# Idle products for TensorE and a newly drawn instruction order in a two-layer hybrid decoder

**Profiler page.** How to read it: one execution, slowest core, us unless ns; L and a number is a source line. 1 busy time by engine, 2 the same in 40 slices (tenths; PEclk the granted TensorE clock), 3 DMA queues, 4 the chain that set the end, 5 groups by cost and what they waited for, 6 DMA issues and landing times.

```text
span 1753.1 us, 25333 instructions; the slowest of 8 cores (1740.8 to 1753.1 us)
## 1 busy us (share of the span) xinstructions
PE 1643.5 (94%) x10140; PEld 773.5 (44%) x10140; DVE 1064.8 (61%) x1976; ACT 806.5 (46%) x1224; POOL 622.9 (36%) x840
## 2 busy tenths in 40 slices
PE   3887888999999999899999999999999999999998
PEld 1343434454444444354544444445444444444443
DVE  2797547876744346778776546778664344655555
ACT  1656733435568664233445663343557775211110
POOL 3487843533324222234343552353332423100000
PEclk9998689999999999999999999999999999999999
DMA  8500897316363039840471829822636402674433
GB/s 154 80 1 1 187 169 102 49 25 96 47 123 60 15 46 215 109 60 9 64 96 16 155 37 194 118 32 42 97 49 121 73 1 48 152 125 73 72 49 108
DMA packets 123476, 143.28 MB, mean 82 GB/s; under 512 B 9168, under 2 KB 91616, under 8 KB 123360
## 3 DMA queue, kind: packets, MB, share of 16 engines
q0 software_dynamic: 100912, 99.07, 41.3%
q1 hardware_dynamic: 22448, 42.60, 7.7%
HBM read 223.95 MB, written 16.78 MB: 137 GB/s over the span
## 4 chain that ended last, share of the span: by engine, by line
PE 80%; DMA 6%; DVE 6%; POOL 4%; ACT 3%; issue 1%; SPq 0%; DVEq 0%; ACTq 0%; POOLq 0%
PE ps L2080 30%; PE ps L2060 16%; PE ps L1086 14%; PE ps L1977 7%; PE ps L1833 4%; PE ps L1878 3%; DMA s_ring<-ffn_w_down 2%; PE ps L1441 2%; DMA s_x<-w_in 1%; DMA s_mix<-w_in 1%; DMA s_wx<-w_in 1%; DVE s_hT L1078 1%; DVE s_hT L2000 1%; PE ps L2043 1%; PE ps L1069 0%
## 5 line engine op out<-in xcount | busy, mean ns | idle before, releaser
L2080 PE MATMUL ps<-s_hT,s_ring 128*128 128x512 bf16 x2816 | 667.5, 380 | 6.4 <-DVE s_sg L2115 1.9
L2080 PEld LDWEIGHTS ps<-s_hT,s_ring 128*128 128x128 bf16 x2816 | 261.4, 98 | 304.6 <-issue 13.3
L2060 PE MATMUL ps<-s_act,s_ring 128*128 128x512 bf16 x1408 | 334.5, 379 | 4.1 <-DVE s_act L2121 1.6
L2131 DVE TENSOR_TENSOR s_x<-s_x,ps 128x512 f32<-128x512 f32 x384 | 254.6, 683 | 76.6 <-PE ps L2060 74.5
L2106 ACT ACTIVATE s_sg<-ps 128x512 f32<-128x512 f32 x176 | 104.9, 597 | 348.1 <-PE ps L2080 341.3
L2115 DVE SCALAR_TENSOR_TENSOR s_sg<-s_sg,ps 128x512 f32<-128x512 f32 x176 | 120.6, 685 | 191.3 <-ACT s_sg L2106 190.5
L2060 PEld LDWEIGHTS ps<-s_act,s_ring 128*128 128x128 bf16 x1408 | 130.1, 98 | 156.6 <-issue 8.2
L1086 PE MATMUL ps<-s_hT,s_x 128*128 128x512 bf16 x768 | 181.9, 386 | 6.7 <-DMA s_x<-w_in 6.7
L2121 DVE SCALAR_TENSOR_TENSOR s_act<-s_sg,ps 128x512 bf16<-128x512 f32 x176 | 120.5, 685 | 64.1 <-PE ps L2080 62.9
L1086 PEld LDWEIGHTS ps<-s_hT,s_x 128*128 128x128 bf16 x768 | 75.0, 99 | 97.4 <-DVE s_hT L1078 7.0
L1850 ACT ACTIVATE s_pt<-ps,s_cF 128x1024 bf16<-128x1024 f32 (+3 forms) x110 | 94.0, 876 | 34.5 <-PE ps L1833 34.4
(11 more groups left out here) (290 smaller groups left out, 2362.7 us busy)
## 6 DMA issues: line engine op xcount, KB each, us to landing
s_ring<-ffn_w_gate POOLq DMA_DIRECT2D x20, 1024.0 KB, 16.9
s_ring<-ffn_w_up POOLq DMA_DIRECT2D x20, 1024.0 KB, 13.5
s_ring<-ffn_w_down POOLq DMA_DIRECT2D x20, 1024.0 KB, 11.3
s_x<-w_in POOLq DMA_DIRECT2D x12, 1024.0 KB, 19.1
s_x<-xT SPq DMA_DIRECT2D x8, 1024.0 KB, 15.3
xspill<-s_x SPq DMA_DIRECT2D x8, 1024.0 KB, 12.1
s_x<-xspill SPq DMA_DIRECT2D x8, 1024.0 KB, 12.3
out<-s_x SPq DMA_DIRECT2D x32, 256.0 KB, 3.4
```

The costliest lines, as they stand in the source:

```text
L2060: i = e.run(e.matmul(ps[:, k, :], wd[:, jb, c * 128:(c + 1) * 128], actr[:, a % NACT, :], start=(jb == 0), stop=(jb == n - 1)))
L2080: i = e.run(e.matmul(ps[:, k, :], wt[:, c, jb * 128:(jb + 1) * 128], hT[:, S // 2, s, c, :], start=c == 0, stop=c == 7))
L2131: e.run(e.tensor_tensor(x, x, ps[:, e.bank('dn', f, g, S, c), :], ALU.add)).then_inc(*e.mark('xa', f, g, S, c))
```

**Starting point.**

| | before |
|---|---|
| time, median of 3 runs | 1756.18 us (1752.66 to 1758.08) |
| profiled execution, its own time | 1754.61 us |
| span of its slowest core (core 1) | 1753.1 us |
| spans of all cores | 1740.8 to 1753.1 us |
| TensorE busy | 1643.5 us (94%) |
| VectorE / ScalarE / GpSimd busy | 61% / 46% / 36% |
| mean granted TensorE clock, core 1 | 0.974 |
| chain that ended last, TensorE's share | 80% |

**Reference program.**

```python
for i in range(DEPTH):                       # 2 layers
    h = rms_norm(x, norm1_w[i])
    pa, pb, pc, pd = jnp.split(h @ w_in[i], IN_SPLITS, axis=-1)
    ya = gmlp_mixer(pa, ...)                 # chunked gating, chunks of 128
    yb = ssd_mixer(pb, ...)                  # Mamba-2 scan, 4 heads, state 128
    yc = pool_mixer(pc, ...)                 # trailing means over 2, 4, 8, 16
    yd = diff_attn_mixer(pd, ...)            # 4 heads, causal, ALiBi
    x = x + jnp.concatenate([ya, yb, yc, yd], axis=-1) @ w_out[i]
    h = rms_norm(x, norm2_w[i])
    x = x + (silu(h @ ffn_w_gate[i]) * (h @ ffn_w_up[i])) @ ffn_w_down[i]
```

**Patch.** It has three parts. A new stream `pe_idle` of rank 2 puts 850 products of a 128x128 tile of ones with itself on TensorE, each at a place where in the rehearsal nothing of rank 0 or 1 can start. Each writes the first 128 columns of a PSUM bank whose content has been read (`borrow` picks it and waits for the readers of its last owner, but doesn't become the owner); nothing reads the result. The jolts of the order are drawn from six seeds in place of one: the first draws all, each further one redraws about 8% of them. And a stream may ask for a head start in urgency (`hurry`), which is zero everywhere here.

```diff
+    def borrow(self, key, banks):
+        self.takes.append((key, banks, 1, None))
+        return banks[0]
...
-SEED, SHAKE = 48, 3.0
+SEEDS = (8614, 9174, 8445, 1235, 6304, 88)
+SHAKE, AGAIN = 3.0, 0.08
...
+def shaken(parts, seeds):
+    keys = [(e, k, n) for e in ENGS for k, segs in enumerate(parts[e]) for n in range(len(segs))]
+    jolt = {}
+    for i, seed in enumerate(seeds):
+        draws = np.random.RandomState(seed).uniform(0.0, 1.0, (2, len(keys)))
+        for j, key in enumerate(keys):
+            if i == 0 or draws[1, j] < AGAIN:
+                jolt[key] = SHAKE * (2.0 * draws[0, j] - 1.0)
+    return jolt
...
-        urge[x] = (r[0], n) if isinstance(r, tuple) else (0, -way[x] + r + jolt[x])
+        urge[x] = (r[0], n) if isinstance(r, tuple) else (0, -way[x] + r - parts[e][k][n]['haste'] + jolt[x])
...
-                    holder[q] = key
+                    if freed is not None:
+                        holder[q] = key
...
+HASTE = (0.0, 0.0, 0.0, 0.0)
+IDLERS = 850
...
+    def pe_idle(e):
+        e.wait_ge(*e.at('ones', 0))
+        e.wait_ge(*e.at('hT', 0, 0, 7))
+        for n in range(IDLERS):
+            k = e.borrow(('idle', n), FB)
+            for w in e.given('idle', n):
+                e.wait_ge(*w)
+            e.run(e.matmul(ps[:, k, 0:128], onesb, onesb))
+            yield
...
-               (0, pe_c), (0, pe_d), (0, pe_dn), ((1,), pe_ffn)],
+               (0, pe_c), (0, pe_d), (0, pe_dn), ((1,), pe_ffn), ((2,), pe_idle)],
```

More of the change, by code:

```diff
@@ L71, in __init__ @@
         self.name = name
-        self.pend, self.steps, self.takes, self.hints = [], [], [], []
+        self.pend, self.steps, self.takes, self.hints, self.haste = [], [], [], [], 0.0
     def at(self, *key):
@@ L95, in take, with hurry @@
         return banks[0]
+    def borrow(self, key, banks):
+        self.takes.append((key, banks, 1, None))
+        return banks[0]
     def bank(self, *key):
         return 0
+    def hurry(self, us):
+        self.haste = us
     def run(self, step):
@@ L198, in take, with borrow @@
         return self.plan.bank[key]
+    def borrow(self, key, banks):
+        return self.plan.bank[key]
     def bank(self, *key):
@@ L203, in room_for, with hurry @@
     def room_for(self, sem, v):
+        pass
+    def hurry(self, us):
         pass
@@ L247, in segments, with urgency @@
         outer = [w for s in r.steps for w in s.waits if w[0] != 'given' and w not in inner] + r.hints
-        out.append({'steps': r.steps, 'takes': r.takes, 'outer': outer, 'ready': None})
+        out.append({'steps': r.steps, 'takes': r.takes, 'outer': outer, 'ready': None, 'haste': r.haste})
     return out
-def urgency(parts, ranks, urge, shake):
+def shaken(parts, seeds):
[7 more added lines that the diff above has]
+    return jolt
+def urgency(parts, ranks, urge, jolt):
     maker, nexts, left, way = {}, {}, {}, {}
@@ L268, in urgency @@
                     left[p] = left.get(p, 0) + 1
-    jolt = {(e, k, n): shake() for e in ENGS for k, segs in enumerate(parts[e]) for n in range(len(segs))}
     todo = [x for x in left if left[x] == 0]
@@ L284, in urgency, with rehearse @@
                 todo.append(p)
-def rehearse(streams, seed=None):
+def rehearse(streams, seeds=None):
     plan = Plan()
@@ L294, in rehearse @@
         parts[e] = [segments(e, fn) for rank, fn in streams[e]]
-    seed = SEED if seed is None else seed
-    dice = np.random.RandomState(seed)
-    urgency(parts, ranks, urge, lambda: dice.uniform(-SHAKE, SHAKE) if seed else 0.0)
+    urgency(parts, ranks, urge, shaken(parts, SEEDS if seeds is None else seeds))
     heads = {e: [None] * len(parts[e]) for e in ENGS}
@@ L1822, in pe_s @@
                 k = e.take(('sc', b, n), B.sbk, 2, freed=[('ex', b, n, len(us) - 1)])
+                e.hurry(HASTE[0] if b == 0 and s == 0 else HASTE[1] if b == 0 else HASTE[2 + s])
                 for w in e.given('sc', b, n):
```

**Outcome.** The edit cost 0.86% of the run time.

The changed kernel takes 1771.47 us (median of 4 runs) against 1754.42 us for the kernel before (median of 4 runs). In some executions of any kernel here one die is granted a lower clock and takes longer; the medians in this document include them, the ratios leave them out. The ratio is 1.0086, with a 95% interval from 1.0045 to 1.0126: the changed kernel is slower, by about 15 us.

What follows compares the result with a forecast made beforehand. TensorE was taken as nearly always busy outside the early stretch (94% of the span), and slowed inside it by a low clock after idling. Sum: 1756 - 18 (clock) + 5 (products) - 1 (order) = 1742 us, range 1720 to 1764 us.

Steps and rivals of the forecast that it cites:

- What bounds the early stretch: From about 50 us until the products are used up: clock falls after TensorE idles; 172 to 200 us runs through other engines.
- The clock's gain: Early stretch: full speed saves at most about 30 us of TensorE's work, of which 18 us counted as regained.
- The products' price: Early stretch: 850 products, about 51 us, against about 44 us idle from 44 to 285 us; 5 us counted lost.
- The price of one product: On TensorE: a product of 128 columns estimated at 0.06 us, from 0.237 us for one of 512 columns.
- The new order: Outside the early stretch: taken as -1 us, since only about 37 us of idle time are left there.
- the strongest way to a slower kernel: Early stretch bound by other engines: clock brings 5 us, products delay 15 us, order loses little; 1768 us; slower, chance 0.19.

**Why the prediction was wrong.**

**The outcome and its main cause.** I forecast 1742 us (1720 to 1764) and a 66% chance of a faster kernel; it took 1771.47 us, a ratio of 1.0086 to before. The main cause is the 850 products themselves: with the instruction order and all waits kept and only the products not issued, the kernel took 1754.6 us, a ratio of 0.9991 (0.9979 to 1.0002). They cost about 17 us net (9 to 24 us by the intervals), since many stand in front of real work that is ready, and the higher clock that they bring did not make up for it.

**What bounds the early stretch (seen, but not carried through).** The prediction read that the clock falls to between 0.50 and 0.69 in windows between 121 and 241 us, and that the chain from 172 to 200 us runs through short pieces of GpSimd, ScalarE and VectorE, with a piece of 16 us of TensorE following at 236 us. Both hold. (The 0.69 is a window in which the clock stood at 1.2 GHz for a part and at 2.4 GHz for the rest.)

**The clock's gain, put at 18 us (wrong; this step failed first).** The clock rose, but less than foreseen: the half-speed time of the profiled core fell from 91.8 to 62.9 us, by a third and not to nothing. None of the products stands between 88 and 154 us, and the first stretch of low clock stayed. TensorE's real work took some 9 to 12 us less, where I had allowed 30 us at most and counted 18 us as regained. On balance with the products none of it came out as time. With only the middle 415 products issued, the same real work (1077 products against 1078) was done from 66 to 252 us at a clock of 0.90 as without any product at 0.83. TensorE had waited there for the other engines, and a faster TensorE waits longer; the one long piece of TensorE on the chain, the output projection at 240 us, did get shorter, by 1.7 us, but began 0.9 us later behind products. The right count was zero for the net of clock and products in this stretch, and the chain's pieces of GpSimd were the evidence for it. With the old order kept and products in its gaps, the mean clock rose to between 0.981 and 0.989 and the kernel still took 0.22% longer. The Trainium skill, in "TensorE: Matmul & The Clock Gate", Terms, puts the penalty of throttled time at about that time times (1 - K/N), half of it at half clock. By that, as an estimate, the kernel before would have had 46 us to regain. The trace gives less: TensorE was busy for only 63.7 of the 91.8 us, so that the full clock could take at most 32 us off its own work.

**The products' price, put at 5 us (wrong; the term that was mis-sized most).** The price of one product was right: 0.06 us estimated, and 76 of them took 4.47 us on the chain, 0.059 us each. The same page of the Trainium skill, "Wait — 56ns, not 53.3ns?", gives 55.6 ns from start to start for 128 columns at full clock; the trace shows 3 ns more. What was wrong is where they stand. I compared 51 us of products with 44 us of idle time between 44 and 285 us and took them to fall into it. They fall into the rehearsal's gaps, and those are others. Only 19.6 us of idle time vanished for the 45.2 us that the products added to TensorE's busy time. By place:

- The first 209, from 47 to 68 us, made the kernel about 5 us late at equal work done (4.5 to 6.5 us on the six cores compared). Ahead of one product of the sum of squares, 76 stand where the kernel without them has no gap at all. With them alone left out, the ratio fell from 1.0086 to 1.0060, or by 4.6 us, which by itself is within the intervals of the two.
- The middle 415 cost 3.3 us (issued alone: ratio 1.0010 against 0.9991 without any), 8 ns each; at equal work done the 287 of them before 252 us cost nothing that can be seen, and the 128 behind it up to 2 us.
- The last 226 stand behind 300 us. I had assumed that the 850 would be used up in the early stretch. TensorE sets the pace there, and they cost 7 us (issued alone: ratio 1.0031 against 0.9991), 31 ns each, of the 59 ns that one takes.

The three parts sum to 4.6 + 3.3 + 7.0 = 14.9 us, near the 17 us of all; each of them is known to some 3 us at best.

**The new order, put at -1 us (right).** With the order kept and the products not issued the ratio was 0.9991, no difference that matters. A draw from the same seeds without the stream gave 1.0029, so that draw cost 0.3%, but the one that was issued cost nothing.

**The other side.** The prediction named as the strongest way to a slower kernel that the clock brings 5 us, the misplaced products cost 15 us and the order a little, for 1768 us, and gave it 19%. That is nearly what happened, though the order lost nothing; its evidence was in the same rows, and I weighed it too low.

What stays open: in the stretch from 66 to 252 us the products and the clock always came together, so that a small gain of the clock (a few us) may hide behind a small price of the products. With the old order kept and 850 products in its gaps, the lag at equal work to the kernel before went from 3.9 us at 66 us to 0.4 us at 252 us, while over 500 products were issued. The six cores compared differ by several us in the lag itself, but each of them caught up, by 2.0 to 5.3 us. That hints that in that order the clock gained more than the products cost there, by some 3.5 us; it was one execution of each kernel, and no run separates the two.

**What to carry to other kernels.**

A clock that was low because TensorE waited for others was here mostly a symptom: before paying to keep it high, look at whether the chain of waits in that stretch runs through this engine, and count only that part. Filler in an in-order instruction stream is placed by somebody's timetable, and it is free only where the chip's own trace shows the gap; I would take its places from the trace, leave a margin, and stop it where the engine sets the pace, which no run here tried as a whole. To price an addition, remove it with the order and the waits kept, as the one fresh draw of the order that was timed moved it by 0.3% by itself.

**What the runs showed of the hardware.**

Products of 128 columns with unchanged operands went through at 59 ns each (76 in 4.47 us), though each had a weight load of about 100 ns on record by its side. In the changed kernel the filler raised the clock mainly where it stood. No product stands between 88 and 154 us, and the low clock that the kernel before had from 121 us (busy 4.37 of 11 us, clock 0.69) was still there one window later: from 132 us TensorE was busy 4.53 of 11 us at 0.55. From 186 us, where 96 products ran, it was 0.92 in place of 0.50. The window from 121 us alone would mislead, with 10.06 us busy at 1.00: the changed kernel has another order and was about 5 us behind by then, and the window held other work. And a mean granted clock of 0.982 in the slower kernel against 0.974 in the faster one shows that this figure doesn't rank kernels.
